# A small projection moved from the gate stage to the start of the kernel, through DRAM

**Profiler page.** The page is one execution under the profiler, slowest core; times in us unless marked ns, Lnnn a source line. Parts: engine busy times, 40 slices in busy tenths (PEclk is TensorE's granted clock), DMA queues, the critical chain, the costliest instruction groups (busy, mean ns, idle before and its releaser), DMA issues.

```text
span 1731.9 us, 20744 instructions
## 1 busy us (share of the span) xinstructions
PE 1699.4 (98%) x8233; PEld 1429.6 (83%) x8233; DVE 1218.1 (70%) x1477; ACT 749.0 (43%) x1109; POOL 246.8 (14%) x238
## 2 busy tenths in 40 slices
PE   7999999999999999999999999999999999999997
PEld 7888887888999888888888888888888888887886
DVE  5663565543997876489957974985798336998788
ACT  4332465653997331553323323332344236634433
POOL 2000011111774225100000000000001123013001
PEclk9999999999999999999999999999999999999999
DMA  5678977687662773184273237217311024884322
GB/s 184 235 269 317 337 257 251 238 326 202 152 147 97 238 274 108 61 292 170 72 266 124 98 136 297 78 58 271 134 49 57 29 86 158 307 318 159 116 97 97
DMA packets 144464, 310.01 MB, mean 179 GB/s; under 512 B 9776, under 2 KB 21616, under 8 KB 139632
## 3 DMA queue, kind: packets, MB, share of 16 engines
q1 hardware_dynamic: 144368, 308.69, 51.6%
HBM read 226.84 MB, written 81.82 MB: 178 GB/s over the span
## 4 chain that ended last, share of the span: by engine, by line
PE 86%; DVE 7%; ACT 3%; DMA 2%; issue 2%; SPq 0%; POOL 0%; POOLq 0%; DVEq 0%; ACTq 0%
PE PS L1043 11%; PE PS L1045 11%; PE PS L1044 11%; PE PS L796 9%; PE PS L798 9%; PE PS L797 9%; PE PS L772 4%; PE PS L1124 3%; PE PS L1126 3%; PE PS L1125 3%; PE PS L935 2%; PE PS L937 2%; PE PS L936 2%; PE PS L957 2%; PE PS L977 1%
## 5 line engine op out<-in xcount | busy, mean ns | idle before, releaser
L1157 ACT ACTIVATE WH<-WB 128x2048 fp32r<-128x2048 f32 x56 | 107.3, 1916 | 285.3 <-PE PS L1045 238.3
L1649 DVE TENSOR_TENSOR WB<-WB,WH 128x2048 fp32r<-128x2048 f32 x56 | 128.2, 2290 | 96.5 <-ACT WH L1157 96.5
L1043 PE MATMUL PS<-WH,AH 128*128 128x512 f32 x448 | 174.7, 390 | 0.5 <-DVE UF L1994 0.5
L1043 PE MATMUL PS<-AH,WH 128*128 128x512 f32 x448 | 174.6, 390 | 0.0
L1045 PE MATMUL PS<-AH,WB 128*128 128x512 f32 x448 | 174.3, 389 | 0.0
L1045 PE MATMUL PS<-WH,AL 128*128 128x512 f32 x448 | 174.3, 389 | 0.0
L1044 PE MATMUL PS<-WB,AH 128*128 128x512 f32 x448 | 174.3, 389 | 0.0
L1044 PE MATMUL PS<-AL,WH 128*128 128x512 f32 x448 | 174.3, 389 | 0.0
L2563 POOL TENSOR_SCALAR SM<-SM 128x1 f32<-128x1 f32 x48 | 24.6, 512 | 839.3 <-ACT SQ L1168 648.5
L796 PE MATMUL PS<-RHL,UH 128*128 128x512 f32 x320 | 125.8, 393 | 1.1 <-DVE H L2014 0.6
L798 PE MATMUL PS<-RHL,UL 128*128 128x512 f32 x320 | 124.7, 390 | 0.0
(11 more groups left out here) (324 smaller groups left out, 4201.6 us busy)
## 6 DMA issues: line engine op xcount, KB each, us to landing
WB<-in_w_ff SPq DMA_DIRECT2D x32, 1024.0 KB, 9.2
AH<-uf_scratch SPq DMA_DIRECT2D x21, 1024.0 KB, 5.3
AL<-uf_scratch SPq DMA_DIRECT2D x21, 1024.0 KB, 7.5
GX<-gates_scratch SPq DMA_DIRECT2D x64, 256.0 KB, 3.7
gates_scratch<-GST SPq DMA_DIRECT2D x56, 256.0 KB, 4.4
H<-in_x SPq DMA_DIRECT2D x16, 512.0 KB, 8.8
RAW<-in_w_in SPq DMA_DIRECT2D x16, 512.0 KB, 7.5
UH<-ugT_scratch SPq DMA_DIRECT2D x8, 1024.0 KB, 7.8
```

Of the source, the lines that this page charges most:

```text
L1043: pe.matmul(bank(b), sh[:, q], mh, start=(k == 0 and kind.fresh), stop=False, skip_group_check=True)
L1157: return act.activation(dst, src, ACT.Copy, **more)
L1649: return dve.tensor_tensor(dst, src, high.bitcast(F32), ALU.subtract)
```

**Old kernel.**

| | before |
|---|---|
| time, median of 3 (lowest to highest) | 1732.67 us (1731.7 to 1732.8) |
| the profiled execution's own time | 1733.87 us |
| its span | 1731.9 us |
| TensorE / VectorE / ScalarE / GpSimd busy | 98% / 70% / 43% / 14% |
| share of the chain that ended last: TensorE, VectorE, ScalarE, DMA | 86%, 7%, 3%, 2% |
| first product of the first query pass | 15.67 us |
| DMA rate from 0 to 5, 5 to 10, 10 to 15 us | 183, 340, 409 GB/s |
| TensorE's waits from 1330 to 1530 us | 0.6 us for a sum, 0.9 us for a low part before a pool step |

**Reference program.**

```python
u = rms_norm(h, g_mix)
z = u @ w_in                      # queries, keys, values, gates
...
ple_gate = sigmoid(rms_norm(h, g_ple) @ w_ple_gate)
h = h + ple_gate * (p @ w_ple_proj)   # p: 1024 x 256, w_ple_proj: 256 x 1024
h = rms_norm(h, g_final)
# then the pool mixer: rms_norm, trailing means, two projections
```

**Patch.** The projection `p @ w_ple_proj` is computed ahead of the first query pass, in 16 tiles, copied out of PSUM to SBUF by ScalarE and stored in DRAM in four blocks of 1 MB. `p`, its weights and the identity matrix are loaded ahead of x. The tiles 0 to 3 of x are turned between the projection's tiles (`P_BETWEEN`). The blocks are read back near the end of the MLP, and `gated` multiplies with them out of SBUF. The projection's weights leave the ring of weight buffers. The first query pass takes 512 columns at once. The other engines' orders at the start follow, and several semaphores are reused.

```diff
-        S_pl = [(slab512(w_pg, 0, 512 * c), slab512(w_pp, 0, 512 * c, 2)) for c in range(2)]
+        S_pl = [slab512(w_pg, 0, 512 * c) for c in range(2)]
+        P_BETWEEN = [7, 9, 12, 14]
 # TensorE, start
-            for t in range(2):
-                to_u("mix", t)
-            late = [{2: (2,), 5: (3,)}, {0: (4,), 2: (5,), 4: (6,), 6: (7,)}]
+            on.wait_ge(*ident_in.of())
+            for j, hf in p_order:
+                on.wait_ge(*p_in[hf].of())
+                take(2 * j + hf, *p_low.of(j, hf))
+                transposes(2 * j + hf, [PST[:, 4 * hf + n, P * j:P * j + P] for n in range(4)]).then_inc(*p_turned.up(j, hf))
+            for n, (c, t) in enumerate(pp_tiles):
+                b, tok = 4 + n % 4, slice(P * t, P * t + P)
+                take(b, *pp_copied.of(c, t))
+                on.wait_ge(*pw_lo_made.of(c))
+                on.wait_ge(*p_low.of(1, t // 4))
+                wh, wl = p_weight(UL, c), p_weight(UL[:, 4:8, :], c)
+                for k in range(2):
+                    pe.matmul(bank(b), PTH[:, k, tok], wh[:, k, :], start=(k == 0), stop=False)
+                    pe.matmul(bank(b), PTL[:, k, tok], wh[:, k, :], start=False, stop=False)
+                    ins = pe.matmul(bank(b), PTH[:, k, tok], wl[:, k, :], start=False, stop=(k == 1))
+                ins.then_inc(*pp_sum.up(c, t))
+                if n in P_BETWEEN:
+                    to_u("mix", P_BETWEEN.index(n))
             for j in range(4):
                 take(4 + j, *spill_low.of("qa", j, 0))
-            for q in range(2):
-                products([by_columns(S_qa, j, 0, 4 + j, spill_sum if q else None, ("qa", j, 0), u_is("mix", 2 * q + 1),
-                                     cols=(256 * q, 256 * q + 256)) for j in range(4)], range(8),
-                         between={k: (lambda t=t: to_u("mix", t))
-                                  for k, (t,) in late[q].items()})
+            products([by_columns(S_qa, j, 0, 4 + j, spill_sum, ("qa", j, 0), u_is("mix", 3)) for j in range(4)], range(8),
+                     between={k: (lambda t=t: to_u("mix", t)) for k, t in {1: 4, 3: 5, 5: 6, 7: 7}.items()})
 # TensorE, gate stage
                     products([gs[0]], range(8))
-                    p_to_columns(0)
-                    p_to_columns(1)
                     products([gs[1]], range(8))
-                    p_to_columns(2)
-                    p_to_columns(3)
                     to_u("ple", 0)
...
-                    products(gs, range(8), [S_pl[0][0]])
-                for t in (t0, t0 + 2):
-                    take(t - t0, *pl_gated.of(0, t))
-                    take(t - t0 + 1, *pl_gated.of(0, t + 1))
-                    products([proj_of(0, t, t - t0), proj_of(0, t + 1, t - t0 + 1)], range(2), [S_pl[0][1]] if t == 2 else ())
+                    products(gs, range(8), [S_pl[0]])
             for t in ts:
...
-                take(b + 1, *pl_gated.of(1, t))
-                products([proj_of(1, t, b + 1)], range(2), [S_pl[1][1]] if last else ())
 # ScalarE, start (VectorE's order follows it)
+            p_hi(0, 0)
+            p_hi(1, 0)
+            pw_hi(0)
+            p_hi(0, 1)
+            p_hi(1, 1)
+            pw_hi(1)
             first_square(0)
+            pp_copy(0, 1)
             first_square(1)
+            pp_copy(2, 3)
+            split_to(0)
...
+            pp_copy(15, 15)
+            split_to(3)
             first_square(4)
             first_square(5)
             first_square(6)
             first_square(7)
+            for n in range(2):
+                on.wait_ge(*pp_out[n].all())
             for t in range(4, 8):
                 u_hi("mix", t)
 # VectorE, gate stage
-                on.wait_ge(*pp_sum.of(c, t))
-                dve.tensor_tensor(s, s, bank(b), ALU.mult).then_inc(*pl_gated.up(c, t))
+                on.wait_ge(*pp_back[g].of())
+                dve.tensor_tensor(s, s, PPT[g][:, t % 4, :], ALU.mult).then_inc(*pl_gated.up(c, t))
 # DMA, start
+            sp.dma_start(ident, A["c_mats"][0]).then_inc(*ident_in.up())
+            for hf in range(2):
+                sp.dma_start(PST[:, 4 * hf:4 * hf + 4, :], p_v[:, 4 * hf:4 * hf + 4, :]).then_inc(*p_in[hf].up())
+                src = w_pp[:, 512 * hf:512 * hf + 512].rearrange("(k p) c -> p k c", p=P)
+                sp.dma_start(p_weight(PWR[:, 4:8, :], hf), src).then_inc(*pw_in[hf].up())
             x_to_h(0, "norm")
             gain("g_mix", "mix")
```

More of the change, by code:

```diff
@@ L151, in ring @@
             if i >= N1:
-                return 1, (i - N1) % NRING
+                return 1, (i - N1 + (i - N1 > 3)) % NRING
             first = S_vb.idx[0]
@@ L608, in build, with p_weight, pp_stage @@
         SQ = at("SQ", 12 * K, [P, D])
-        PST = at("PST", 32 * K, [P, NT, 256])
-        p_in = landing("p_in", [()])
-        PTH, PTL = (at(f"PLE{n}", (40 - 16 * i) * K, [P, 2, D], F32R) for i, n in enumerate("HL"))
+        PST = at("PST", OX + 32 * K, [P, NT, 256])
+        ident_in, p_in = landing("ident_in", [()]), [landing(f"p_in{hf}", [()]) for hf in range(2)]
+        PTH, PTL = (at(f"PLE{n}", OX + (40 + 8 * i) * K, [P, 2, D], F32R) for i, n in enumerate("HL"))
         quarters = [(j, hf) for j in range(2) for hf in range(2)]
-        p_turned, p_high, p_low = (signal(n, quarters) for n in ("p_turned", "p_high", "p_low"))
+        p_order = [(j, hf) for hf in range(2) for j in range(2)]
+        p_turned, p_high, p_low = (signal(n, p_order) for n in ("p_turned", "p_high", "p_low"))
+        pw_in = [landing(f"pw_in{c}", [()]) for c in range(2)]
+        pw_hi_made, pw_lo_made = signal("pw_hi_made", [(0,), (1,)]), signal("pw_lo_made", [(0,), (1,)])
+        PWR = at("PWR", OU + 32 * K, [P, NT, D])
+        pp_tiles = [(c, t) for c in range(2) for t in ts]
+        pp_sum, pp_copied = signal("pp_sum", pp_tiles), signal("pp_copied", pp_tiles)
+        pp_d = scratch("pp", [4, P, 2048])
+        pp_out = [landing(f"pp_out{n}", [(g,) for g in (n, n + 2)]) for n in range(2)]
+        P_BETWEEN = [7, 9, 12, 14]
+        def p_weight(v, c):
+            return v[:, 2 * c:2 * c + 2, 512:1024]
+        def pp_stage(n):
+            return UF[:, n % 8, 512:1024]
+        PPT = [at(f"PPT{g}", off, [P, 4, 512]) for g, off in enumerate((40 * K, 32 * K, 24 * K, 40 * K))]
+        pp_back = [follows(v, [()]) for v in (*qs_in[0], *qs_in[1])]
         SG = [at(f"SG{i}", 2048 * i, [P, 512]) for i in range(4)]
@@ L618, in build @@
         pl_keys = [(0, t) for t in late_first] + [(1, t) for t in ts]
-        pg_sum, pp_sum, pl_opened, pl_gated = (signal(n, pl_keys) for n in ("pg_sum", "pp_sum", "pl_opened", "pl_gated"))
-        pl_added = signal("pl_added", pl_keys[:NT])
-        pl_added_end, h2_normed = signal("pl_added_end", each), signal("h2_normed", each)
+        pg_sum, pl_opened, pl_gated = (follows(v, pl_keys) for v in (kd_sum, kd_high, va_low))
+        pl_added = follows(w_normed, pl_keys[:NT])
+        pl_added_end, h2_normed = follows(vs_added, each), follows(kd_low, each)
         pool_kinds = [Kind(1, 0, True), Kind(2, 4, True), Kind(5, 4, True), Kind(6, 0, False), Kind(7, 0, False), Kind(3, 4, False),
@@ L693, in build @@
         gr_in = landing("gr_in", [(g,) for g in range(4)])
-        gr_high, gr_low = (signal(n, [(g,) for g in range(4)]) for n in ("gr_high", "gr_low"))
+        gr_high, gr_low = (follows(v, [(g,) for g in range(4)]) for v in (vl_copied, fl_added))
         tiles = [(g, j) for g in range(4) for j in range(2)]
@@ L699, in build @@
             follows(v, tiles) for v in (w_topped, w_summed, w_inverted, w_phigh, w_added))
-        shift_dve = signal("shift_dve", [(g, j, s) for g, j in tiles for s in (1, 4) if s < 2 << g])
+        shift_dve = follows(spill_low, [(g, j, s) for g, j in tiles for s in (1, 4) if s < 2 << g])
         shift_pool = signal("shift_pool", [(g, j, s) for g, j in tiles for s in (2, 8) if s < 2 << g])
@@ L777, in to_u @@
                 on.wait_ge(*normed.of(s, t))
-                on.wait_ge(*consts_in.of("c"))
                 for q in range(2):
@@ L877, in sum_logs @@
                 take(0, *c_copied.of())
+                on.wait_ge(*consts_in.of("c"))
                 on.wait_ge(*log_dve.of("done"))
@@ L1054, in tensor @@
             step(55, {s: (lambda s=s: to_u("ple", 4 + s)) for s in range(4)})
[L1057 to L1064, removed]
             for t0 in (4, 0):
@@ L1068, in tensor @@
                     take(4 + t - t0, *pl_opened.of(0, t))
-                gs = [by_tokens(S_pl[0][0], t, 4 + t - t0, pg_sum, (0, t), u_is("ple", t)) for t in range(t0, t0 + 4)]
+                gs = [by_tokens(S_pl[0], t, 4 + t - t0, pg_sum, (0, t), u_is("ple", t)) for t in range(t0, t0 + 4)]
                 if t0:
                     products([gs[0]], range(8))
-                    p_to_columns(0)
-                    p_to_columns(1)
                     products([gs[1]], range(8))
-                    p_to_columns(2)
-                    p_to_columns(3)
```

(126 more changed lines are left out.)

**Outcome.**

| | before | after |
|---|---|---|
| time, median (lowest to highest) | 1732.18 us (1731.56 to 1732.80, 4 runs) | 1741.47 us (1741.07 to 1746.12, 4 runs) |
| the profiled execution's own time | 1733.87 us | 1741.26 us |
| its span | 1731.9 us | 1739.5 us |
| second half of the first query pass starts | 45.82 us | 73.53 us |
| first product of the gate stage | 1341.61 us | 1368.00 us |

A forecast was written before the change was run, and what follows sets the result against it. TensorE, 98% busy, was taken to bound the kernel: a start 19.4 us longer against about 18.9 us saved in the gate stage gave +0.5 us, with a little for ScalarE, so 1733.5 us, range 1728.5 to 1738.5.

The forecast's parts named there:

- 2.5 us for small waits: Kernel start, projection and first query pass: a slow first stretch and small waits for copies, 2.5 us of the 63.3.
- The projection was to start near 10.5 us: Kernel start: 2.1 MB of p, weights and identity land first, the last at 9 to 10 us; start estimated near 10.5.
- 23.8 us of moved work: Gate stage: taken off TensorE, sixteen projection tiles at 22.2 us and the sixteen transposes of p at 1.6 us.
- 44 us of products: Kernel start: projection and first query pass at 0.23 us a product, 44 us of the 63.3.
- 1.9 us for the last transposes: End of the 512-wide first query pass: its last transposes are not covered, costing 1.9 us.
- The second half was to start near 65.2 us: First query pass: second half starts near 65.2 instead of 45.82 us, 19.4 us later.
- 512 columns at once were to save nothing per column: First query pass: the 512-wide pass saves nothing per column.
- 4.9 us of waits: Gate stage without the projection as cover: three gaps of 2.9, about 1.8 and 0.2 us, leaving about 18.9 us saved.
- The gap behind the four sigmoids: Gate stage, first gate column's second half: its four banks are free only after four sigmoids, 2.9 us later.
- the one at VectorE's row of work: Gate stage's end: VectorE runs 8.2 us unbroken while TensorE has 5.5 and 1.6 us left; wait about 1.8 us.
- the later wait: After the gate stage's end: the existing 0.9 us wait for an operand grows by 0.2 us.
- The sum of +0.5 us: Whole kernel: second half starting 19.4 us later against about 18.9 us saved in the gate stage gives +0.5 us.

**Why the prediction was wrong.**

The forecast was 1733.5 us, with a range of 1728.5 to 1738.5 us; the change took 1741.47 us. The main cause is a wait that the forecast had only as part of its 2.5 us for small waits: the projection's ninth tile is copied into the space of the first, whose store stands in the DMA queue behind all loads of x, weights and constants. The store was ready at 17.85 us and issued at 30.56 us; ScalarE waited for it 8.94 us, TensorE 5.93 us, and then TensorE worked at half clock to 40 us, 1.9 us more. With space of its own for every tile, and nothing else moved but ScalarE's wait for the stores, the kernel took 1734.61 us, ratio 1.0012 (1.0002 to 1.0021), against 1741.47 us, ratio 1.0059, for the change. With the old space and only two stores moved forward in the queue it took 1735.35 us. So 6 to 7 of the 9.3 us by which the change is slower are this wait and what follows from it.

Point by point:

- The projection was to start near 10.5 us, behind its loads: right, it started at 10.52 us. The kernel before has its first work of TensorE at 9.54 us, and behind 10.5 us only one wait of 2.2 us was left to fill, so the 23.8 us of moved work could gain little there.
- From there to the second half of the first query pass the forecast added 44 us of products, 6.3 us of transposes, 1.9 us for the last transposes, and 2.5 us for "a slow first stretch and small waits for copies". The last term is the step that failed. In the change it measured 63.0 - 44.2 - 6.3 - 1.7 = 10.8 us, and 7.8 of them are the store's wait with the half clock behind it. The waits for copies were taken as small without a look at what a copy itself waits for: the place of the stores in the queue's order. The second half was to start near 65.2 us and started at 73.53; with space of its own for every tile it started at 65.35. The other terms of the start were thus right in sum.
- 512 columns at once were to save nothing per column: not quite. With the pass in two goes of 256 columns each product took 0.122 us, where half of a 512-wide one is 0.116 us. Its last transposes were to stay uncovered, at 1.9 us: right, 1.67 us. The two nearly cancel: with space of its own for every tile, the kernel took 1734.53 us with two goes and 1734.61 us with 512 columns at once.
- The gate stage was to give back 23.8 us less 4.9 us of waits, 18.9 us: right, it gave 18.6 us. The gap behind the four sigmoids was 2.79 us (2.9 forecast), the one at VectorE's row of work 1.61 us (1.8); the later wait, forecast to grow by 0.2 us, grew by 0.03. That the first of them is a matter of ScalarE's order was shown: with space of its own for every tile and the sigmoids moved ahead of the last copies it vanished, and the kernel took 1730.80 us, ratio 0.9990 (0.9980 to 0.9999).
- The sum of +0.5 us thus describes a kernel without the store's wait. Such a kernel measured 2.2 us above before, inside the range that was given; the change itself lay 3 us above the range.

The clock's part needs a word on its own. In the trace of the change the granted clock is 1.00 at 26 to 29 us, falls to 0.50 (1.2 GHz) while TensorE stands, and is 1.00 (2.4 GHz) again from 40 us on. The Trainium skill, page "TensorE: Matmul & The Clock Gate", Part 1, says that the default state is the throttled one and that activity releases it. The trace agrees: TensorE did nothing when its clock fell, and it rose again while TensorE worked, and products then stand 0.23 instead of 0.43 us apart. The wait of TensorE cost a third more here than its own length, 7.8 us for 5.93. Against what stands below the table of the kernel before, that kernel is not at full clock throughout either: its first products of 256 columns stand 0.21 us apart up to 19 us and 0.12 us apart from then on. The view of the granted clock reads 1.00 in that stretch, so there the distances between the products have to be read instead.

What stays open is the 2.2 us that the kernel with space of its own for every tile lies above before. The two traces do not place them, because their spans are the same (1731.9 us): with own space the second half starts 19.5 us later, the gate stage gives back 17.0 us, in an execution where half clock followed the 2.79 us gap, and the rest of the kernel is 2.5 us shorter. Without the gap behind the sigmoids the kernel ends 1.7 us under before, just clear of the noise, so closing one gap is enough to turn the sign.

**What to carry to other kernels.**

Work that is moved into idle time brings its own transfers, and a transfer's place in the issuing engine's order counts as much as its bytes: for every buffer that is used twice, look up where its store stands in that order, and whether loads that nobody needs yet stand ahead of it. Here the ready store waited 12.7 us for its turn, and two stores moved forward brought 1735.35 instead of 1741.47 us. Work that is taken away from the engine that bounds the kernel was also cover for the waits of others; before counting it as gain, look at which readers and which orders set the time then. What a wait of TensorE costs is to be read with the granted clock behind it: 7.8 us for 5.93 here.

**What the runs showed of the hardware that was not expected.**

While 400 GB/s of loads were under way, the issue of four weight transfers took 9.13 us of the queue (15.70 to 24.87 us), and a small constant's 2.76 us soon after, where the first transfers of the kernel were issued in 0.40 to 0.51 us each; everything behind them waited, ready or not. The trace before has the same, so it could have been read ahead of the change:

```profile
10.33 9.29 SPq L2662 DMA_DIRECT2D RAW<-in_w_in  x4
```

The same 2.79 us gap of TensorE in the gate stage was followed by full clock in the trace of the change and in that of the kernel with own space and two goes of 256 columns. It was followed by half clock, with products 0.43 us apart, in the traces of the kernel with own space alone (1734.61 us) and of the kernel with only two stores moved forward (1735.35 us). What decides between the two was not tried.
